# A hybrid decoder trunk: sample values dealt between gate columns, kept halves and squares added on VectorE, second norm spread by DMA, first loads reordered

### What does this kernel compute?

```python
def rmsnorm(x, g):
    return x * rsqrt(mean(x * x, -1) + EPS) * g

xn = rmsnorm(x, ln1_g)                                   # 1024 prompt tokens and 8 sample tokens
u, v, q, k, va, ga, gb = split(xn @ w_in)
a = gelu(u) * (tril(W_s[g]) @ rmsnorm(gelu(v)) + b[g])    # 8 groups of channels, chunks of 128
b = sliding_window_attention(q, k, va, sinks, slopes)     # samples: cached keys and values
h = sigmoid(ga) * (a @ w_oa) + sigmoid(gb) * (b @ w_ob)
x = x + h @ w_out
x = x + square(relu(rmsnorm(x, ln2_g) @ w_up)) @ w_down   # d_ff = 4 * 1024
y = rmsnorm(x, lnf_g)
```

### What was edited?

- The 32 small matmuls of the cached values are issued in four groups of eight, each ahead of half a gate column, and no longer in one run.
- Halves 6 and 7 of h are no longer added by an accumulating DMA: SyncE's queue loads the kept half into the buffer of gate a, and VectorE adds it. The accumulating DMA of the weights' second sum for G_OUT moves behind `add_h(5)`.
- Of the eight squares of the second norm GpSimd adds 1, 2 and 3, VectorE 5, 6 and 7, and each then adds its two rows, so that TensorE's sum over the channels has one row in place of two. The temporary of the squares is replaced by free parts of `h_t`.
- The reciprocal roots go to DRAM and come back spread over the partitions by DMA, in place of nine matmuls and three copies out of PSUM. VectorE waits for them at the first relu of G_UP, which moves from half step 4 to 6, and the second from 5 to 7.
- The loads of the first key and value weights are issued behind the fifth tile of x, and the first products of keys and values one token tile earlier; the first weight splits are moved.
- The four residual quarters are issued from ScalarE's queue, one in half step 9 of G_OA and three in G_OUT.

```diff
+        FIN_UP = {6: (0,), 7: (1,), 10: (2,), 11: (3,), 12: (4,), 13: (5, 6)}
         def finished(g, w):
-            return [(g - 1, 7)] * (w == 0 and g > 0) + [(g, m) for m in FIN.get(w, ())]
+            return [(g - 1, 7)] * (w == 0 and g > 0) + [(g, m) for m in (FIN_UP if g == G_UP else FIN).get(w, ())]
+        def square_at(m):
+            return c_half(h_t, {1: 6, 2: 7, 3: 6, 5: 7, 6: 6, 7: 7}[m])
+        RES_AT = {(G_OA, 9): (0, 0), (G_OUT, 0): (0, 1), (G_OUT, 2): (1, 1), (G_OUT, 4): (1, 0)}
...
             for t in range(NBLK):
                 sp.dma_start(x_stage[:, t, :], x_prompt[0, t * P:(t + 1) * P, :]).then_inc(x_in[t], 16)
+                if t == 4:
+                    for half, col in ((0, OK), (1, OVA)):
+                        sp.dma_start(kv_raw[:, :, half * HD:(half + 1) * HD],
+                                     w_in[:, col:col + HD].rearrange("(k p) n -> p k n", p=P)).then_inc(kv_in, 16)
...
                 halves = [(half * HD, w_in[:, g * HD + col:(g + 1) * HD + col].rearrange("(k p) n -> p k n", p=P))
                           for half, col in ((0, OK), (1, OVA))]
-                if g == 0:
-                    for col, src in halves:
-                        sp.dma_start(kv_raw[:, :, col:col + HD], src).then_inc(kv_in, 16)
-                else:
+                if g > 0:
                     load(j, s, [(raw[:, s, :, col:col + HD], src) for col, src in halves])
                 load_block(j + 1, 1 - s, w_in, 0, g * 2 * P + OQ)
...
                         bring(g, xn, xn_keep, ((1, 0), (0, 0), (0, 1), (1, 1))[w - 9], xn_in)
-                    if g == G_OA and w in (9, 10, 11, 12):
-                        bring(g, res, x_keep, ((0, 0), (0, 1), (1, 0), (1, 1))[w - 9], res_in)
+                    if g == G_OA and w == 6:
+                        sp.wait_ge(h_kept[3], 2 * 16)
+                        for m in (6, 7):
+                            sp.wait_ge(*dve_done(G_OA, m - 6))
+                            sp.dma_start(c_half(gate, m - 6), keep_half(h_keep, m)).then_inc(hk_in[m - 6], 16)
...
                                      sq_v[0:NB, KT - 2:KT, HT:HT + D // 2]).then_inc(vs_stored, 16)
+                    if g == G_UP and w == 3:
+                        sp.wait_ge(rs_ready, 1)
+                        with nc.allow_non_contiguous_dma(reason="one number of each token, 4 KB"):
+                            sp.dma_start(rs_keep[0, 0:SEQ].rearrange("(t p) -> p t", p=P), rstd[:, 0:NBLK]).then_inc(rs_kept, 16)
+                            sp.dma_start(rs_keep[0, SEQ:T].rearrange("(p a) -> p a", a=1), rstd[0:NB, NBLK:NTOK]).then_inc(rs_kept, 16)
+                        sp.wait_ge(rs_kept, 32)
+                        sp.dma_start(rstd_b[:, :], rs_keep.to_broadcast([P, T])).then_inc(rb_in, 16)
                     if w == 3:
                         sp.wait_ge(wp_split, 14 * g + 4)
...
             def add_square(m):
                 pool.wait_ge(sq_ready, m + 1)
-                th = C_ORDER[m // 2][1]
-                acc = sq_acc[:, :, th * HT:(th + 1) * HT]
-                nc.gpsimd.tensor_tensor(acc, acc, sq_tmp[:, :, :], ALU.add).then_inc(sq_added, 1)
+                if m > 1:
+                    pool.wait_ge(sq_added, m - 1)
+                acc = sq_acc[:, :, 0:HT]
+                nc.gpsimd.tensor_tensor(acc, acc, square_at(m), ALU.add).then_inc(sq_added, 1)
...
                 if g not in (G_U, G_OUT, G_UP):
                     add_s3(g)
-                if g != G_UP:
+                if g not in (G_OUT, G_UP):
                     add_s2(g)
                 add_s4(g)
...
                         add_h(m)
                     add_s3(G_OUT)
-                    for m in range(4, 8):
+                    for m in range(4, 6):
                         add_h(m)
+                    add_s2(G_OUT)
                 if g == G_OUT:
-                    for m in (1, 2, 3, 5):
+                    for m in (1, 2, 3):
                         add_square(m)
+                    pool.wait_ge(sq_added, 3)
+                    nc.gpsimd.tensor_tensor(sq_acc[:, 0, 0:HT], sq_acc[:, 0, 0:HT], sq_acc[:, 1, 0:HT], ALU.add).then_inc(sq_added, 1)
                     add_s3(G_UP)
-                    add_square(6)
                     add_s2(G_UP)
-                    add_square(7)
                     pool.wait_ge(var_ready, 1)
                     nc.gpsimd.tensor_tensor(rstd[:, :], var[:, :], mhalf[:, :], ALU.pow).then_inc(rs_ready, 1)
...
                 bank_high(n)
-                if n in (2, 5):
-                    w_high(n // NT + 2)
+                if n == 1:
+                    w_high(2)
+            w_high(3)
...
                     elif g == G_GA:
                         act.wait_ge(*dve_done(G_U, m))
+                    elif g == G_UP and i == 2:
+                        act.wait_ge(sq_summed, 4)
...
                     act.wait_ge(*c_moved(g, m))
-                    act.wait_ge(*dve_done(G_OA, 7))
+                    act.wait_ge(h_summed, 2)
                     k0 = MH * C_ORDER[m // 2][0] + 2 * (m % 2)
...
+            def bring_residual(kh, th):
+                if (kh, th) == (1, 1):
+                    act.wait_ge(xp_split, 2 * 7 * (G_OA + 1))
+                else:
+                    act.wait_ge(t_added, t_count(G_OA, 10))
+                cols = slice(th * HT, (th + 1) * HT)
+                act.dma_start(res[:, MH * kh:MH * kh + MH, cols],
+                              x_keep[MH * P * kh:MH * P * (kh + 1), cols].rearrange("(k p) t -> p k t", p=P)).then_inc(res_in[kh, th], 16)
             def square_v(m):
...
                     act.wait_ge(xp_split, 2 * (7 * G_OUT + 6) + 1)
                 else:
-                    dst = sq_tmp[:, :, :]
-                    act.wait_ge(sq_added, (1, 2, 3, 5, 6, 7).index(m))
+                    dst = square_at(m)
+                    if m in (3, 5, 6):
+                        act.wait_ge(sq_added, {3: 1, 5: 2, 6: 3}[m])
+                    elif m == 7:
+                        act.wait_ge(sq_summed, 1)
                 nc.scalar.activation(dst, c_half(res, m), ACT.Square).then_inc(sq_ready, 1)
...
                     if e != G_V:
                         finish(e, m)
+                if (g, w) in RES_AT:
+                    bring_residual(*RES_AT[g, w])
...
                             square_v(7)
                         scale_v(t)
-                for m in {(G_OUT, 11): (0, 1), (G_OUT, 12): (2, 3), (G_OUT, 13): (4, 5), (G_UP, 0): (6,), (G_UP, 1): (7,)}.get((g, w), ()):
+                for m in {(G_OUT, 11): (0, 1), (G_OUT, 12): (2, 3), (G_OUT, 13): (4,), (G_UP, 0): (5, 6), (G_UP, 1): (7,)}.get((g, w), ()):
                     square(m)
...
                     scale_x(t - 1)
+                if t == 5:
+                    split_lo(1, 1)
                 if t >= 2:
                     low(t - 2)
-                if t == 5:
-                    split_lo(1, 1)
...
                 bank_low(n)
-                if n in (2, 5):
-                    split_lo(n // NT + 2, n // NT % 2)
+                if n == 1:
+                    split_lo(2, 0)
             dve.wait_ge(xn_kept[3], 2 * 16)
             dve.wait_ge(xn_kept[4], 16)
             mask(0)
+            split_lo(3, 1)
             bank_low(3 * NT - 1)
             recip(0)
...
                     tt(slot, slot, banks(p), ALU.subtract if minus else ALU.add).then_inc(out_v, 1)
+            def add_square(m):
+                dve.wait_ge(sq_ready, m + 1)
+                if m > 5:
+                    dve.wait_ge(sq_summed, m - 5)
+                acc = sq_acc[:, :, HT:T]
+                tt(acc, acc, square_at(m), ALU.add).then_inc(sq_summed, 1)
             def finish_up(g, m):
                 dve.wait_ge(*c_moved(g, m))
+                dve.wait_ge(rb_in, 16)
                 c = c_half(c_of[g], m)
                 th = C_ORDER[m // 2][1]
...
                 tt(c, c, c_half(gate, m), ALU.mult).then_inc(fin_v, 1)
+            def add_kept(m):
+                dve.wait_ge(hk_in[m - 6], 16)
+                dve.wait_ge(*dve_done(G_OA, m))
+                c = c_half(h_t, m)
+                tt(c, c, c_half(gate, m - 6), ALU.add).then_inc(h_summed, 1)
...
                 elif g == G_OUT:
-                    dve.wait_ge(h_added[6 + n], 16)
+                    dve.wait_ge(h_summed, n + 1)
...
                     dve.wait_ge(mixed, NTOK)
+                elif g == G_OUT:
+                    dve.wait_ge(h_added[4 + n], 16)
                 dve.wait_ge(t_added, t_count(g, 1 + (2 * n if g == G_OUT else n)))
...
                 if h > 0 and (g, w) != (G_U, 0):
                     out_dve(h - 1)
+                if (g, w) == (G_UP, 2):
+                    add_square(7)
+                    dve.wait_ge(sq_summed, 3)
+                    tt(sq_acc[:, 0, HT:T], sq_acc[:, 0, HT:T], sq_acc[:, 1, HT:T], ALU.add).then_inc(sq_summed, 1)
                 if (g, w) == (G_V, 13):
                     variances_v(0)
                 if h + 1 < HALVES:
```

(76 more changed lines are left out.)

### What does the profiler show before the change?

How to read it: one execution, slowest core, us unless ns; L and a number is a source line. 1 busy time by engine, 2 the same in 40 slices (tenths; PEclk the granted TensorE clock), 3 DMA queues, 4 the chain that set the end, 5 groups by cost and what they waited for, 6 DMA issues and landing times.

```text
span 1556.5 us, 28886 instructions
## 1 busy us (share of the span) xinstructions
PE 1532.4 (98%) x12254; PEld 1502.3 (97%) x12254; DVE 1075.3 (69%) x1441; ACT 764.2 (49%) x1153; POOL 198.7 (13%) x199
## 2 busy tenths in 40 slices
PE   7999999999999999999999999999999999999998
PEld 7998989999999999999999999999999999999997
DVE  7566664314687686857677676977697769776975
ACT  6565565414546645565533745434543454345533
POOL 7132232100001310000020310000000000000001
PEclk9999999999999999999999999999999999999999
DMA  9521011317695344545595355455454545454612
GB/s 249 191 61 35 28 30 30 95 43 186 184 309 149 108 108 128 136 119 140 148 264 142 117 115 163 109 147 125 136 136 136 136 121 145 115 142 120 156 32 110
DMA packets 108296, 200.13 MB, mean 129 GB/s; under 512 B 18624, under 2 KB 46272, under 8 KB 100840
## 3 DMA queue, kind: packets, MB, share of 16 engines
q1 hardware_dynamic: 90264, 127.15, 24.5%
q0 software_dynamic: 10384, 64.00, 21.1%
q10 hardware_dynamic: 7520, 7.14, 1.4%
HBM read 121.28 MB, written 19.30 MB: 90 GB/s over the span
## 4 chain that ended last, share of the span: by engine, by line
PE 92%; DVE 3%; issue 2%; ACT 1%; DMA 1%; POOL 0%; SPq 0%; ACTq 0%; DVEq 0%; POOLq 0%
PE ps L1730 69%; PE ps L1478 13%; PE ps L1466 3%; PE ps L1565 2%; PE ps L1547 2%; PE ps L1504 1%; PE ps L1708 1%; DVE y_t L1455 1%; DMA wbuf<-wbuf 1%; DVE wp_lo L1238 0%; DVE xp_lo L1244 0%; ACT wp_hi L747 0%; DMA x_stage<-in_x_prompt 0%; DVE k_lo L1102 0%; PE ps L1652 0%
## 5 line engine op out<-in xcount | busy, mean ns | idle before, releaser
L1730 PE MATMUL ps<-xp_hi,wp_hi 128*128 128x258 f32 x3136 | 888.5, 283 | 4.8 <-DVE wp_lo L1238 3.5
L1730 PE MATMUL ps<-xp_lo,wp_hi 128*128 128x258 f32 x3136 | 890.5, 284 | 0.0
L1730 PE MATMUL ps<-xp_hi,wp_lo 128*128 128x258 f32 x3136 | 884.4, 282 | 0.0
L1730 PEld LDWEIGHTS ps<-xp_hi,wp_hi 128*128 128x128 f32 x3136 | 595.3, 190 | 6.8 <-DVE wp_lo L1238 4.2
L1730 PEld LDWEIGHTS ps<-xp_hi,wp_lo 128*128 128x128 f32 x3136 | 595.0, 190 | 0.0
L1730 PEld LDWEIGHTS ps<-xp_lo,wp_hi 128*128 128x128 f32 x3136 | 592.9, 189 | 0.0
L747 ACT ACTIVATE wp_hi<-wbuf 128x1024 fp32r<-128x1024 f32 x196 | 207.7, 1060 | 529.7 <-PE ps L1730 522.9
L1238 DVE TENSOR_TENSOR wp_lo<-wbuf,wp_hi 128x1024 fp32r<-128x1024 f32 x196 | 247.2, 1261 | 159.4 <-ACT wp_hi L747 159.4
L1478 PE MATMUL ps<-xn_hi,w_hi 128*128 128x344 f32 x456 | 151.8, 333 | 0.9 <-DVE q_st L1105 0.9
L1478 PE MATMUL ps<-xn_lo,w_hi 128*128 128x344 f32 x456 | 146.6, 322 | 0.0
L1478 PE MATMUL ps<-xn_hi,w_lo 128*128 128x344 f32 x456 | 146.6, 321 | 0.0
(11 more groups left out here) (205 smaller groups left out, 1598.7 us busy)
## 6 DMA issues: line engine op xcount, KB each, us to landing
wbuf<-wbuf POOLq DMA_DIRECT2D x57, 1024.0 KB, 7.6
wbuf<-in_w_up SPq DMA_DIRECT2D x24, 1024.0 KB, 5.4
wbuf<-in_w_down SPq DMA_DIRECT2D x24, 1024.0 KB, 5.0
wbuf<-in_w_in SPq DMA_DIRECT2D x18, 1024.0 KB, 5.5
raw<-in_w_in SPq DMA_DIRECT2D x38, 256.0 KB, 3.3
wbuf<-in_w_ob SPq DMA_DIRECT2D x6, 1024.0 KB, 7.3
wbuf<-in_w_oa SPq DMA_DIRECT2D x6, 1024.0 KB, 5.0
wbuf<-in_w_out SPq DMA_DIRECT2D x6, 1024.0 KB, 11.0
```

The source lines that it names most:

```text
L1730: last = mm(ps[:, 2 * p + b, 0:HN], w[:, (2 * n + p // 2) % 2, k, p % 2 * P:(p % 2 + 1) * P], x[n % 2][:, k, b * HN:(b + 1) * HN], start=( ...
```

### How long did it take before?

| | before |
|---|---|
| time, median of 3 runs | 1558.52 us (1554.1 to 1558.84) |
| profiled execution | time 1558.26 us, span 1556.5 us |
| mean granted TensorE clock | 0.994 of full |
| PE busy | 1532.4 us (98%) |
| VectorE, ScalarE, GpSimd busy | 1075.3, 764.2, 198.7 us (69%, 49%, 13%) |
| share of PE in the chain that ended last | 92% |
| HBM traffic | 90 GB/s over the span |

### Faster or slower?

| | before | changed |
|---|---|---|
| median | 1557.54 us (1554.1 to 1558.84, 4 runs) | 1538.53 us (1537.01 to 1539.45, 4 runs) |
| profiled execution: time, span | 1558.26, 1556.5 us | 1539.22, 1537.0 us |
| mean granted TensorE clock | 0.994 | 0.998 |

The account below looks back on a forecast made before the run. TensorE, busy for 98% of the span, was taken as the bound. Savings of 1.5 + 1.9 + 1.2 + 3.5 + 2.5 + 1.0 = 11.6 us from 1558.5 us gave 1547 us, between 1541 and 1554.

Parts of the forecast that it names:

- the waits near 820 us: TensorE's 3.5 us wait on the low parts follows GpSimd's accumulating DMA queue; taking two h additions out saves 2.5 us.
- the start: At the kernel's start, earlier keys and values can fill a TensorE wait of 2.1 us; 1.0 us was taken.
- the second norm: Less TensorE time in and behind the channel sums and in the spreading matmuls: 6.6 us forecast, from 1.9, 1.2 and 3.5.
- the halved channel sums: In the second norm, the channel sums take about 3.8 us for 36 records and half go: 1.9 us.
- the nine spreading matmuls and their wait: In the second norm, the stretch from 909.44 to 913.15, 3.7 us, goes; 3.5 us was taken.
- the half clock behind the sums: Behind the second norm's channel sums, a clock of 0.58 cost 1.5 us, of which 1.2 us was taken as saved.
- The residual quarters: Moving the four residual loads changes nothing that TensorE waits for; no gain was counted.
- Cached values: Behind the single run of 64 records the clock averages 0.82, losing 2.2 us; dealt in four groups, 1.5 us is saved.
- The rival: Reciprocal roots' DRAM trip lands 20 us late, VectorE holds back the low parts: about 1567 us; chance of slower 0.05.

### Why was the prediction right in its direction and wrong in its size?

The forecast was 1547 us, 11.6 us less than before; measured were 1538.5 us, 19.0 us less. The main cause of the measured gain is time of TensorE itself: matmuls that are gone, waits that are gone, and the half clock that followed those waits. In the profiled executions TensorE is busy for 11.2 us less and idle for 8.3 us less. "In the trace" below is the lead that the changed kernel gains at a place over the kernel before, matmul matched with matmul; a quarter is 24 matmuls of a block product. Two terms of the forecast sum failed by their size, the waits near 820 us and the start; together they are 6.5 of the 7.4 us by which the forecast gain was too small. The largest single part is the second norm; with the whole of it put back as it was, the kernel took 1547.2 us, 8.7 us more than the changed one.

**Second norm: 6.6 us forecast, 7.2 us in the trace.** The forecast added 1.9 us for the halved channel sums, 3.5 us for the nine spreading matmuls and their wait, and 1.2 us for the half clock behind the sums. The first two held: the sums fell from 3.9 to 1.9 us, and with the spreading matmuls the 3.5 us from 909.4 to 912.9 us went (the 3.7 us that was read for them ran to the modelled end of the last one, and the next product had started 0.2 us sooner). The third failed: behind the sums the clock was 0.58 before and 0.57 after, and the next quarter of a product still took 4.5 us in place of 2.9. In its place 1.7 us at the head of G_UP went, which the forecast had not seen, though the trace had them: several short waits of TensorE, 0.65 us of idle time in all, and the slower first matmul behind each. VectorE's additions of two tiles took 3.5 and 4.0 us there beside GpSimd's additions of squares, and 1.2 us elsewhere, and the sums waited for GpSimd's last addition. Now GpSimd adds three squares, all of them before that stretch, and no idle time is left. That the additions made the waits is read from these rows; no run put them back alone. So it is luck that the total, 6.6 us, came so near. The Trainium skill's page "GPSIMD Engine Reference" (Specifications) says that GpSimd shares its SBUF interfaces with VectorE, with contention where VectorE reads two SBUF inputs; the trace agrees, with 1.2 us alone against 4.0 us beside GpSimd.

**Waits near 820 us: 2.5 us forecast, 6.0 us in the trace.** This is the first step that was mis-sized. The forecast said that the wait of TensorE for low parts "follows the queue of accumulating DMAs on GpSimd", priced the reported 3.5 us alone and took a part of it. The stretch of 30 us had 3.7 us of idle TensorE and a clock of 0.94 (about another 1.8 us), and the quarter behind the second wait took 4.9 us in place of 2.9. The waits of TensorE were worth over half as much again as their row said. The cause was half right as well. Two transfers were late, a kept half of h and a sum of weights, in a stretch in which the residual, 4 MB, was loaded among the weights. "The residual quarters change nothing that TensorE waits for" is wrong as it stands: with the two halves of h put back as accumulating DMAs, the weight sum in its old place, and the residual left in its new places, the kernel took 1539.5 us; with the residual put back alone 1538.3 us; with both put back 1543.1 us, and TensorE waited 2.2 us again. Either edit is enough, against 1538.5 us for the changed kernel; what the second adds, at most 1 us, is not told from nothing. Of the 6.0 us of the trace 4.5 us came back with both undone; the second wait was then 0.5 us and not 1.6 us, and why is open.

**Start: 1.0 us forecast, 4.0 us in the trace.** This is the second step that was mis-sized. The forecast took half of a wait of 2.1 us, for fear that the tiles of x behind the moved loads would come late. TensorE waited for none of them. 2.8 us of idle time went, because a wait of 0.9 us for the queries near 51 us, on the page but not in the forecast, went too; and with it went 1.2 us of half clock behind the first wait, which the trace of the kernel before had as a clock of 0.88 and 0.95 from 10 to 30 us. With the first keys and values put back, the kernel took 1543.1 us, 4.6 us more, with both waits back, the first at 2.7 us, and the clock at 0.79.

**Cached values: 1.5 us forecast, 2.2 us in the trace, 0.6 us in the median.** The forecast was that the low clock behind the single run of 64 records would go. That was right for the profiled execution: in four groups of 16 records of 1.1 us each the clock stayed at 1.00. But with the 64 records put back in one run four runs gave 1536.9 to 1540.6 us, so the clock does not always fall behind it, and the gain is not told from nothing.

**The rival did not come.** The trip of the reciprocal roots through DRAM was feared to hold VectorE. The stores of single numbers were issued at 894.2 us and let the spreading load start at 902.8 us, 8.6 us later; that landed 6.1 us on, at 908.9 us. VectorE used it at 913.3 us, with 4.4 us to spare. The move of the first relu by two half steps made that room: one half step takes 5.75 us, so two are 11.5 us, and at its old place VectorE would have waited.

Put back one at a time, the parts (second norm, start, the waits near 820 us, cached values) cost 8.7, 4.6, 4.5 and 0.6 us, together 18.4 of the 19.0 us. That this sum comes so near is in part luck. Held against the kernel before as timed beside each of them, the same four are 7.0, 4.1, 4.0 and -1.1 us, together 14.0 us; and half-clock stretches behind the channel sums, worth about 1.6 us each, came in some of the executions and not in others.

### What carries over to other kernels?

Price a wait of TensorE by the granted clock of the windows behind it as well as by its own row: here waits of 3.0 us (2.1 and 0.9) and 3.5 us were worth 4.0 and 6.0 us. Where transfers come late in a crowded stretch, ask for every load in it whether it has to be there; one late chain may have two sufficient remedies, and only undoing both shows what they are worth. A half-clock stretch behind a short run of narrow matmuls comes in some executions and not in others, so one profile does not settle what its removal brings.

### What did the runs show of the hardware that was not expected?

The same 18 records of one column each, 1.97 us long, were followed by two different clocks. In the changed kernel the window behind them was granted 0.57. With the residual loads put back it was 1.00, and the product quarter behind them took 2.9 us and not 4.5 us. The window of that second kernel, from the sums on:

```profile
890.00:895.00 5.00, 5.00 (x45) 4.96 (x44) 4.87 (x8) 2.13 (x2) 2.66 (x2) 1.00 0.00 0
```

The clock was 1.00 also with the start or the cached values put back, and 0.57 also with the halves of h put back, alone or together with the residual loads. The changed kernel's own four runs fall in pairs: 1537.0 and 1537.8 us with a mean clock of 0.999, 1539.2 and 1539.5 us with 0.998; the stretch costs 1.6 us, which is about the distance. The kernel before spreads more widely: of seven executions the fastest took 1553.6 us with a mean clock of 0.997 and the slowest 1558.9 us with 0.993, so part of the 19.0 us hangs on how often its clock falls (fastest against fastest it is 1553.6 - 1537.0 = 16.6 us). In each kernel with 18 records TensorE had no idle time in the 60 us ahead of them and ran the same matmuls, so what differed was not in the program's order of matmuls. The Trainium skill's page "TensorE: Matmul & The Clock Gate" (Part 1: The HAM clock gate) says that the hardware's watch on TensorE's activity runs freely beside the program, and that for this reason the count of slow matmuls at a kernel's start differs between runs of one kernel. No trace here shows the watch itself, and these stretches are not at the start; a clock that differs between executions of one kernel is what the changed kernel's mean clocks of 0.999 and 0.998 show.
